# Reversed query order, early first scale rows, zero-padded rope keys and 272-column weight chunks in a three-layer block

### What is the reference?

```python
# first layer: 8 heads of 64, T5 bias by distance, one block of 256 keys
n = rms_norm(h, norm1_g)
proj = n @ w_in                     # split into mq mk mv gq gk gv g_low g_out gate_moba gate_gla
l_own = q @ k.T * scale + bias[:, t5_bucket(d_own)]    # causal; softmax; @ v
# GLA: 4 heads, chunks of 64, log decay from g_low (16 columns)
o = where(causal, q_dec @ k_inv.T) @ v + q_dec @ state
# even layer: p = rms_norm(h) @ even_w_in, its last 16 columns are the gates of the mLSTM
#             columns 6144 to 7167 are z_b, of which silu is taken
# odd layer: logits of 8 heads, 128 columns without position and 64 rotated ones (rope), one rotated key for all heads
logits = qn @ kn.T + rope(qr) @ rope(kr).T
```

### Which lines change?

The norm1 scales get a small tile of their own, which is loaded and turned first; the other vectors are turned after the mq product. Queries of the first attention are stored in reversed token order inside each tile of 128, so that the bias can be read from the rows without the copies; the probabilities are turned back as they are copied after their transpose, and the reciprocals by a product with a flipped identity. The chunks glow and eg take 256 columns of gv1 and ew1 along with their 16. The rope key is stored twice, padded with zeros, so that its product uses all 128 rows. The GLA output products are grouped by kind.

```diff
-VEC_LOADS = [("norm1", "norm1_g"), ("gbias", "gla_gate_bias"), ("gout", "gla_out_norm_g"), ("norm2", "norm2_g"),
+VEC_LOADS = [("gbias", "gla_gate_bias"), ("gout", "gla_out_norm_g"), ("norm2", "norm2_g"),
              ("epre", "even_g_pre_2"), ("hn", "even_hn_g_2"), ("opre", "odd_g_pre_2"),
...
-VECS = vec_plan([("norm1", 8), ("gbias", 4), ("gout", 2), ("norm2", 8), ("mq", 1), ("mk", 1),
+VECS = vec_plan([("gbias", 4), ("gout", 2), ("norm2", 8), ("mq", 1), ("mk", 1),
                  ("epre", 8), ("hn", 8), ("opre", 8), ("gq", 3), ("gkv", 2)])
...
             chunk(name, w_in, n0, 512, 8, "n1")
-        chunk("glow", w_in, 3584, 16, 8, "n1")
+        chunk("glow", w_in, 3328, 272, 8, "n1")
         for name, n0 in [("gq", 1536), ("gk", 2048), ("gv0", 2560), ("gv1", 3072),
...
                          ("gg0", 5648), ("gg1", 6160)]:
-            chunk(name, w_in, n0, 512, 8, "n1")
+            chunk(name, w_in, n0, 256 if name == "gv1" else 512, 8, "n1")
         for n in range(2):
...
         if STAGES >= 2:
-            for name, n0 in [("ea0", 0), ("eg", 7168), ("eb0", 1024), ("ea1", 512), ("eb1", 1536), ("eq", 3072), ("ek", 3584),
+            for name, n0 in [("ea0", 0), ("eg", 6912), ("eb0", 1024), ("ea1", 512), ("eb1", 1536), ("eq", 3072), ("ek", 3584),
                              ("ev0", 4096), ("ev1", 4608), ("eo0", 5120), ("ew0", 6144), ("eo1", 5632),
                              ("ew1", 6656), ("ez0", 2048), ("ez1", 2560)]:
-                chunk(name, e_in, n0, 16 if name == "eg" else 512, 8, "en")
+                chunk(name, e_in, n0, {"eg": 272, "ew1": 256}.get(name, 512), 8, "en")
             for part in (range(8, 16), range(0, 4), range(4, 8)):
...
-        AUX = [("vec",)] + split_keys("n1", 8) + [("bias",)]
+        AUX = [("n1g",)] + split_keys("n1", 8) + [("bias",), ("vec",)]
         AUX += [("qkT", w, j) for w in range(2) for j in range(2)]
...
         AUX += [("gqT", 0), ("gqT", 1), ("gkT", 0), ("gkT", 1)]
-        AUX += [("pv", 0), ("pv", 1), ("kdt", 0), ("kdt", 1), ("ga", 0), ("ga", 1)]
+        AUX += [("prc",), ("pv", 0), ("pv", 1), ("kdt", 0), ("kdt", 1), ("ga", 0), ("ga", 1)]
         AUX += [("kv", j, i) for j in range(3) for i in range(2)]
...
         ident = sb("ident", [P, P])
+        n1g_in, n1g = sb("n1g_in", [8, P]), sb("n1g", [P, 8])
         vec_in, vec = sb("vec_in", [P, P]), sb("vec", [P, P])
...
         PT = sb("PT", [P, 24, P], c=c1)
+        flip = sb("flip", [P, P], c=c1)
         MV = sb("MV", [P, NT, 512], c=c1)
...
             SOB = sb("SOB", [P, NT, D], c=c3)
+            EZB = sb("EZB", [P, NT, 256], c=c3)
             gng, gnb = sb("gng", [P, D], c=c3), sb("gnb", [P, D], c=c3)
...
             KR0, KR = sb("KR0", [P, NT, 64], c=c4), sb("KR", [P, NT, 2, 64], c=c4)
-            KRT = sb("KRT", [P, TOK], c=c4)
+            KRT = sb("KRT", [P, 2, TOK], c=c4)
             QNT, KNT = sb("QNT", [P, 8, TOK], c=c4), sb("KNT", [P, 8, TOK], c=c4)
...
             pool.dma_start(gup[:, :], A["gla_gate_up"][0]).then_inc(sem("gup_in"), 16)
-            for name, key in VEC_LOADS[1::2]:
+            for name, key in VEC_LOADS[0::2]:
                 r, n = VEC_ROWS[name]
...
+            chain(pool.memset(flip[:, :], 0.0))
+            pool.affine_select(out=flip[:, :], in_=flip[:, :], compare_op=ALU.not_equal, fill=1.0, base=1 - P,
+                               pattern=[[1, P]], channel_multiplier=1).then_inc(sem("flip"), 1)
             aux_done(pool, ("bias",))
...
             pool.wait_ge(sem("bias_out"), 16)
-            one = bass.AP(tensor=A["skew"].tensor, offset=A["skew"].offset, ap=[[512 * P, 8], [0, P - 1], [1, 384]])
-            pool.dma_start(A["skew"][:, 1:P, 0:384], one).then_inc(sem("skew_out"), 16)
-            pool.wait_ge(sem("skew_out"), 16)
             for a in range(2):
-                src = bass.AP(tensor=A["skew"].tensor, offset=A["skew"].offset + 512 * P * a + P - 1,
-                              ap=[[511, P], [1024 * P, 4], [1, TOK]])
+                src = bass.AP(tensor=A["skew"].tensor, offset=A["skew"].offset + 512 * P * a,
+                              ap=[[1, P], [1024 * P, 4], [1, TOK]])
                 pool.dma_start(B1[:, 4 * a:4 * a + 4], src).then_inc(sem("bias_in"), 16)
...
+            act.dma_start(n1g_in[:, :], A["norm1_g"][0].rearrange("(r c) -> r c", c=P)).then_inc(sem("n1g_in"), 16)
+            use("natural_log_exp_and_others")
             act.wait_ge(sem("vec_zero"), 1)
-            for name, key in VEC_LOADS[0::2]:
+            for name, key in VEC_LOADS[1::2]:
                 r, n = VEC_ROWS[name]
...
             act.wait_ge(sem("consts"), 1)
+            aux_done(act, ("n1g",))
+            split_hi("n1", range(4), lambda k: n1g[:, k:k + 1])
+            pump("mq", -3)
+            split_hi("n1", range(4, 8), lambda k: n1g[:, k:k + 1])
+            pump("mq", 0)
             for n in range(2):
                 act.wait_ge(sem(f"x_in{n}"), 16)
-            aux_done(act, ("vec",))
-            split_hi("n1", range(4), lambda k: gain("norm1", k))
-            pump("mq", -3)
-            split_hi("n1", range(4, 8), lambda k: gain("norm1", k))
-            pump("mq", 0)
             norm_stats(0, lambda t: None)
...
             for t in range(NT):
-                copy_out("glow", gl[:, t], t, scale=rms(0, t))
+                acc_wait(act, "glow", t)
+                act.activation(GV[:, t, 768:1024], acc_of("glow", t)[:, 0:256], ACT.Copy, scale=rms(0, t))
+                acc_free(act.activation(gl[:, t], acc_of("glow", t)[:, 256:272], ACT.Copy, scale=rms(0, t)), "glow")
             pump("gq")
...
+            aux_done(act, ("vec",))
             for j in range(2):
...
                 aux_wait(act, ("pt", i))
-                aux_free(act.activation(flat(PT[:, 4 * i:4 * i + 4]), bank(("pt", i))[:, :], ACT.Copy), ("pt", i))
+                aux_free(act.activation(PT[:, 4 * i:4 * i + 4, ::-1],
+                                        bank(("pt", i))[:, :].rearrange("p (k q) -> p k q", k=4), ACT.Copy), ("pt", i))
             pump("gv1")
             for t in range(NT):
-                copy_out("gv1", GV[:, t, 512:1024], t, scale=rms(0, t))
+                copy_out("gv1", GV[:, t, 512:768], t, scale=rms(0, t))
             for t in range(NT):
...
                     copy_out("ea0", AV[:, t, 0:512], t, scale=rms(2, t))
+                pump("eg")
+                for t in range(NT):
+                    acc_wait(act, "eg", t)
+                    act.activation(EZB[:, t], acc_of("eg", t)[:, 0:256], ACT.Copy, scale=rms(2, t)
+                                   ).then_inc(sem("zb_copied"), 1)
                 pump("eb0")
...
                             act.wait_ge(sem("etmp_used"), t + 1)
-                        copy_out(f"ew{n}", ETMP[:, t], t, ACT.Silu, rms(2, t))
+                        if n == 0:
+                            copy_out("ew0", ETMP[:, t], t, ACT.Silu, rms(2, t))
+                        else:
+                            use(TABLES[ACT.Silu])
+                            act.activation(ETMP[:, t, 256:512], EZB[:, t], ACT.Silu)
+                            copy_out("ew1", ETMP[:, t, 0:256], t, ACT.Silu, rms(2, t))
...
             chain(dve.memset(rmask[:, :].rearrange("p (c e) -> p c e", e=64)[:, :, 0:1], 0.0))
-            aux_wait(dve, ("vec",))
-            aux_free(dve.tensor_copy(vec[:, :], bank(("vec",))[:, 0:P]), ("vec",))
-            split_lo("n1", range(4), lambda k: gain("norm1", k))
+            aux_wait(dve, ("n1g",))
+            aux_free(dve.tensor_copy(n1g[:, :], bank(("n1g",))[:, 0:8]), ("n1g",))
+            split_lo("n1", range(4), lambda k: n1g[:, k:k + 1])
             pump("mq", -3)
-            split_lo("n1", range(4, 8), lambda k: gain("norm1", k))
+            split_lo("n1", range(4, 8), lambda k: n1g[:, k:k + 1])
             pump("mq", 0)
...
             aux_free(dve.tensor_copy(bias_rows, bank(("bias",))[0:8, :]), ("bias",))
+            aux_wait(dve, ("vec",))
+            aux_free(dve.tensor_copy(vec[:, :], bank(("vec",))[:, 0:P]), ("vec",))
...
                     aux_wait(dve, key)
-                    aux_free(dve.tensor_scalar(QKT[:, w, 2 * j:2 * j + 2], halves(key), gain(("mq", "mk")[w], 0),
+                    dst = QKT[:, w, 2 * j:2 * j + 2].rearrange("p k (t q) -> p (k t) q", t=2)
+                    src = bank(key)[:, :].rearrange("p (k q) -> p k q", k=4)
+                    aux_free(dve.tensor_scalar(dst[:, :, ::-1] if w == 0 else dst, src, gain(("mq", "mk")[w], 0),
                                                (0.125, 1.0)[w], ALU.mult, ALU.mult), key)
...
             pump("gv1")
-            dve.wait_ge(sem("p_recip"), 1)
+            aux_wait(dve, ("prc",))
+            aux_free(dve.tensor_copy(flat(pst[:, 1]), bank(("prc",))[:, 0:16]), ("prc",))
+            aux_done(dve, ("prc",))
             for t in range(NT):
                 aux_wait(dve, ("pv", t))
```

(38 more changed lines are left out.)

### Where does the old version spend its time?

How to read it: one execution, slowest core, us unless ns; L and a number is a source line. 1 busy time by engine, 2 the same in 40 slices (tenths; PEclk the granted TensorE clock), 3 DMA queues, 4 the chain that set the end, 5 groups by cost and what they waited for, 6 DMA issues and landing times.

```text
span 906.4 us, 10691 instructions
## 1 busy us (share of the span) xinstructions
PE 874.2 (96%) x4015; PEld 704.5 (78%) x4015; DVE 499.5 (55%) x754; ACT 476.7 (53%) x756; POOL 39.2 (4%) x66
## 2 busy tenths in 40 slices
PE   4999999999999999999998999999999899999996
PEld 3888787788888888888885766888888697787685
DVE  4566734555676666435545434856765556555363
ACT  4547644754366555334345364338764567555451
POOL 2100000000000000810000010000000000000000
PEclk9999999999999999999977999999999999999999
DMA  5873445356456565767442414534564547265021
GB/s 178 263 223 120 133 137 140 117 167 206 160 187 191 181 186 186 182 227 252 145 152 80 142 46 161 162 94 163 187 216 154 151 148 253 71 196 164 1 93 47
DMA packets 76579, 141.92 MB, mean 157 GB/s; under 512 B 8489, under 2 KB 10836, under 8 KB 76528
## 3 DMA queue, kind: packets, MB, share of 16 engines
q1 hardware_dynamic: 72432, 134.37, 47.1%
q0 software_dynamic: 4032, 6.86, 2.5%
q10 hardware_dynamic: 64, 0.02, 0.0%
HBM read 140.12 MB, written 2.63 MB: 157 GB/s over the span
## 4 chain that ended last, share of the span: by engine, by line
PE 90%; ACT 4%; DVE 4%; issue 1%; DMA 1%; POOL 0%; DVEq 0%; ACTq 0%; POOLq 0%
PE acc L1518 25%; PE acc L1520 25%; PE acc L1519 25%; PE aux L1547 2%; PE aux L1780 2%; PE aux L1844 1%; PE aux L1969 1%; PE aux L1968 1%; ACT whi L530 1%; PE aux L1959 1%; PE aux L1903 1%; PE aux L1769 1%; DVE wlo L385 1%; DMA vec_in<-in_odd_g_q 1%; PE aux L1646 1%
## 5 line engine op out<-in xcount | busy, mean ns | idle before, releaser
L385 DVE TENSOR_TENSOR wlo<-raw,whi 128x1024 fp32r<-128x1024 f32 (+2 forms) x257 | 304.8, 1203 | 241.4 <-ACT whi L530 240.8
L530 ACT ACTIVATE whi<-raw 128x1024 fp32r<-128x1024 f32 (+2 forms) x257 | 264.9, 1045 | 259.5 <-PE acc L1520 219.6
L1518 PE MATMUL acc<-whi,a_hi 128*128 128x512 f32 (+3 forms) x720 | 284.8, 396 | 3.1 <-DVE wlo L385 1.5
L1520 PE MATMUL acc<-whi,a_lo 128*128 128x512 f32 (+3 forms) x720 | 279.6, 388 | 0.0
L1519 PE MATMUL acc<-wlo,a_hi 128*128 128x512 f32 (+3 forms) x720 | 279.4, 388 | 0.0
L1518 PEld LDWEIGHTS acc<-whi,a_hi 128*128 128x128 f32 x720 | 139.5, 194 | 35.2 <-issue 7.0
L1520 PEld LDWEIGHTS acc<-whi,a_lo 128*128 128x128 f32 x720 | 139.3, 194 | 26.8
L1519 PEld LDWEIGHTS acc<-wlo,a_hi 128*128 128x128 f32 x720 | 139.5, 194 | 26.2 <-issue 0.7
L1518 PE MATMUL acc<-whi,b_hi 128*128 128x512 f32 x234 | 92.4, 395 | 0.1
L1520 PE MATMUL acc<-whi,b_lo 128*128 128x512 f32 x234 | 91.2, 390 | 0.0
L1519 PE MATMUL acc<-wlo,b_hi 128*128 128x512 f32 x234 | 91.1, 389 | 0.0
(11 more groups left out here) (318 smaller groups left out, 765.4 us busy)
## 6 DMA issues: line engine op xcount, KB each, us to landing
raw<-in_even_w_in SPq DMA_DIRECT2D x56, 512.0 KB, 3.8
raw<-in_w_in SPq DMA_DIRECT2D x52, 512.0 KB, 4.2
raw<-in_w_up SPq DMA_DIRECT2D x32, 512.0 KB, 4.5
raw<-in_w_down SPq DMA_DIRECT2D x32, 512.0 KB, 4.5
raw<-in_even_w_out SPq DMA_DIRECT2D x16, 512.0 KB, 3.6
raw<-in_odd_w_in SPq DMA_DIRECT2D x16, 512.0 KB, 4.2
raw<-in_odd_w_out SPq DMA_DIRECT2D x12, 512.0 KB, 4.1
raw<-in_w_branch_gla SPq DMA_DIRECT2D x8, 512.0 KB, 3.4
```

Of the source, the lines that this page charges most:

```text
L385: return e.tensor_tensor(w_view(wlo[u % SPLIT], u), w_view(raw[u % RAW], u), w_view(whi[u % SPLIT], u).bitcast(F32), ALU.subtract)
L530: act.activation(w_view(whi[u % SPLIT], u), w_view(raw[u % RAW], u), ACT.Copy).then_inc(sem("hi_done"), 1)
L1518: pe.matmul(acc_of(c, t), ah[:, ts], hi[:, k], start=first, stop=False)
L1520: ins = pe.matmul(acc_of(c, t), al[:, ts], hi[:, k], start=False, stop=last)
```

### How long did it take before?

| | before |
|---|---|
| median of 3 runs | 907.76 us (906.8 to 912.4) |
| profiled execution, its time / span | 908.23 us / 906.4 us |
| TensorE busy | 874.2 us, 96% of the span |
| VectorE / ScalarE busy | 499.5 us (55%) / 476.7 us (53%) |
| mean granted TensorE clock | 0.975 |
| step of a 512-column product in the chain of waits | 0.23 us, and 0.43 us where the granted clock is about half |
| 16-column chunks, by the timeline | glow 53.96 to 59.20 us, eg 462.99 to 470.8 us |
| loads of x, issued 0.81 to 1.76 us | land 3.8 to 4.6 us after issue |
| weight units of w_in, issue to landing | 4.2 us (median) |
| TensorE's longest waits | 11.1 us at the start, 3.6 us before L1760, 3.4 us before L1547, 2.2 us before L1623 |

### What happened to the run time?

Faster: a run takes 2.7% less time than it did.

| | before | after |
|---|---|---|
| median | 907.56 us (4 runs) | 882.67 us (4 runs, 881.98 to 885.33) |
| ratio after / before | | 0.9728, 95% interval 0.9689 to 0.9767 |
| profiled execution, span | 906.4 us | 880.6 us |
| TensorE busy | 874.2 us (96%) | 852.5 us (97%) |
| VectorE / ScalarE busy | 499.5 / 476.7 us | 501.0 / 476.6 us |

The kernel is 24.9 us faster, against 24.8 forecast (907.76 to 883). The other engines are as busy as before. Of the 25.8 us by which the span is shorter, 21.7 are busy time of TensorE and 4.1 are time in which it stood idle.

The account below looks back on a forecast made before the run. TensorE, busy 96% of the span, was taken as the bound. Savings at the start, chunks, rope logits and GLA, less the flip product, sum to 29 us; 4 given back for waits leaves 25, so 883 us, range 874 to 893.

Parts of the forecast that it names:

- grouped GLA products: GLA output products: grouping them by kind avoids changes of array shape and saves some 1.4 us.
- Narrow chunks: Chunks glow and eg, widened with gv1 and ew1 columns: 256 or 272 columns step at about 0.12 us; about 16 us.
- The second part: Wide products behind the 16-column chunks: half clock, read as too little array work in the chunk ahead; 1.8 and 2.4 us back.
- Rope logits: Rope logits: product pairs cost 0.43 us, 0.63 after a shape change; four changes in each of eight heads go, 6.2 us.
- Start: Kernel start: with only norm1 rows needed and the table load earlier, first product at about 11 us, 6 us less.
- The 4 us set aside for waits of TensorE around the shortened chunks: Around the shortened chunks: 4 us of the 29 given back for TensorE waiting on the two other engines.
- Bias copy worth nothing: First attention's bias copy: it lay under the products, so removing it is worth nothing.
- flip product: Added product with the flipped identity in the first attention: costs 0.3 us.
- Late weights: Ten narrow weight units: each waiting a whole 4.2 us landing would cost 42 us, giving 925; slower given 0.01.

### Why was the prediction right in its sum, and where its steps missed?

The prediction was 883 us, the kernel took 882.67. The main cause of the gain is the widening of the two 16-column weight chunks to 272 columns, with 256 columns taken from two neighbours, and it was named: with these four chunks put back alone, the kernel took 897.61 us, so they are worth 14.9 of the 24.9 us (14.0 by the ratios to the kernel before, measured again in that session). The rest, by the two traces laid side by side, is the rope product on the whole array (5.2), the earlier start (3.2), the grouped GLA products (1.3 to 1.4, forecast 1.4), and a clock that happened to be full in one stage (1.3). TensorE's queue is the bound nearly throughout, 96% and 97% busy, so each of these came out at the end almost whole: 25.8 us by the stages, 25.8 by the span.

- **Narrow chunks, forecast 16 us, measured 15.3 by the stages and 13.8 to 14.9 by putting them back. Right, in both parts.** The forecast took a 16-column chunk to cost nearly what one of 256 columns costs, and the clock of the products behind it as well. At the full clock a 16-column product keeps TensorE for a step of 0.11 us, one of 272 columns for 0.128 (6.12 us for 48), one of 256 for 0.121 (5.8 us for 48). So the 16 columns were nearly the price of 256, and taking 256 columns of the neighbour along cost 0.8 us in the first chunk, while the neighbours got 5.0 and 5.2 us shorter. Each product has its own load of 128 weight columns in the trace, and these follow each other at the same 0.11 us; that the load sets the step is an inference, as no run changed the load alone. The Trainium skill, "TensorE: Matmul & The Clock Gate", section LDWEIGHTS, puts a load of 128 columns at 128 / 1.2, about 107 ns; the trace agrees at the full clock, but inside the second 16-column chunk, at the half clock, the step was 0.21 us, and there the measurement decides.
- **The second part is the clock.** Behind both 16-column chunks the 512-column products stepped at 0.43 in place of 0.23 us, at a granted clock of 0.55 and 0.52 in those stretches, that is 1.2 in place of 2.4 GHz for most of them. Inside the second chunk it fell too, so that this chunk took 7.8 us. TensorE was never idle there: it was busy with thin products. With 272 columns the clock stays at 1.00, and those stretches gave back 1.7 and 2.4 us. With the 16-column chunks put back it fell again to 0.59 and 0.53, in a kernel without the copies of the bias.
- **Rope logits, forecast 6.2 us, measured 5.2. The mechanism was right, the size a little large.** The forecast put 0.2 us on each of four changes a head between products on 128 and on 64 rows of the array. With 64-row products kept but grouped by kind, halving the changes of shape in a head, the stage took 27.33 us against 25.23 with none and 30.47 with four: two neighbouring 64-row products took 1.06 us, 0.43 each and 0.2 for the change. A product padded to 128 rows takes the same 0.43. So the zero rows are free and the change of shape is what cost. The Trainium skill, "TensorEngine Tiling (Array Packing)", section Key Properties, says that a change of the tiling mode drains the engine; the trace agrees so far as each change cost time, 0.15 to 0.2 us. The missing 1 us: a change back into transposes costs 0.15 rather than 0.2, and with faster products the maximum and the exponentials come into sight, about 0.6 us of waiting in the stage. The prediction had seen that slack as tight.
- **Start, forecast 6 us, measured 3.2. This step failed.** The forecast moved the first product to about 11 us, by the landing of x and of the norm1 rows, and counted all of that as gain. The product did start at 10.38, 7.3 us earlier, though what held it was the first unit of weights, which landed at 7.99 us, 6.2 after its issue. But 4.1 us were given back before the query transposes. The product that makes the bias (1.0 us) had run in idle time and now stands between products. About 1.1 went to a longer run of slow first steps (12 products at 0.42 us or more, against 7 and two that were slow in part). And 1.8 are the transpose of the other scale rows and a new wait of 1.5 behind it: VectorE stood 7.8 us for that transpose, which comes behind the mq product, while the weights of mk lay ready to be split. With that transpose and copy moved behind mk the wait went, and the way from the first product to the query transposes fell from 38.49 to 36.45 us; the total, 881.6 us, is within the spread.
- **The 4 us set aside for waits of TensorE around the shortened chunks: wrong place.** No such wait came. TensorE's long waits on the other engines are those of before (3.6, 3.4 and 2.2 us). The time that was lost against the forecast was lost at the start.
- **Bias copy worth nothing: held, as far as the traces go.** With the 127 copies of the bias and the token order back, and without the flip product, TensorE got no new wait on weights or bias between the first product and 100 us, and the stages up to 96 us agree within 0.3 us. The total was 885.02, 2.3 more than after (0.6 by the ratios, whose intervals overlap). The profiled execution was 3.2 us longer, and 1.4 of it is the clock in a stage that also ran at the lower clock in a kernel with reversed queries. The flip product cost 0.2 us.
- **Late weights, the way to a slower kernel: did not happen.** The forecast feared that ten weight units with narrower rows would each wait a whole landing. With rows of about 1 KB the loads ran at 169 to 306 GB/s in the windows of the wide chunks and behind them, and TensorE never waited for them there.

That the sum met the median within half a microsecond is in part luck. Two errors cancel: 2.8 us too much at the start and 1.0 at the logits, against 4 us set aside for waits that did not come. And a clock gain of 1.3 us was not forecast.

### What carries over to other kernels?

Here 48 products of 16 columns cost nearly as much as 48 of 256, and the clock of what followed: if a narrow product is needed, give it columns of a neighbour. Where products of different array shape alternate, pad with zeros to one shape, or group them by shape. When a load is taken off the head of the queue, look for the load that holds the first product next, and follow the next consumer of what was pushed back: in an in-order engine a copy that can wait must not stand ahead of work that can't.

### What did the runs show of the hardware that was not expected?

A busy TensorE can lose its clock: 48 products of 16 columns without a gap were followed, in two places and in two kernels, by products at half speed (granted clock 0.52 to 0.59). The same 25 instructions behind the same 2.2 us wait ran at 1.00 or at 0.61 to 0.65 in kernels whose instructions there are alike, a difference of 1.3 us; a trace of one execution can credit a change with such a stage. The kernel after still has stretches at the half clock, in the even and odd layers (0.64 from 517.5 to 522.2 us, 0.58 from 700.8 to 709.0), and their length differs from one profiled execution to the next. And at the start the products of the kernel after step at 0.43 us up to 15.8 us, although the windows there show a granted clock of 1.00: the trace's record of the clock begins only at 16.0 us, and the time ahead of it counts as full. The step in the chain of waits tells the speed more surely than that column.
